# First expert item's token rows by one-hot matmuls; gate and residual broadcasts ahead of the logits

**Profile.** The page is one execution under the profiler, slowest core; times in us unless marked ns, Lnnn a source line. Parts: engine busy times, 40 slices in busy tenths (PEclk is TensorE's granted clock), DMA queues, the critical chain, the costliest instruction groups (busy, mean ns, idle before and its releaser), DMA issues.

```text
span 1794.9 us, 22062 instructions
## 1 busy us (share of the span) xinstructions
PE 1633.4 (91%) x8191; PEld 1307.6 (73%) x8191; DVE 1242.9 (69%) x1262; ACT 1015.9 (57%) x923; POOL 86.8 (5%) x126
## 2 busy tenths in 40 slices
PE   5699768999999997786879999999999999999993
PEld 3556446888788885664768888888888888888882
DVE  1635455655556656465478989898988888888884
ACT  2425733422221124467367868787877777787873
POOL 4001100010010010010010000000000000000000
PEclk8899979999999999897879999999999999999997
DMA  9366635553545554330389999999999999999995
GB/s 340 118 185 208 193 111 141 164 188 108 165 139 175 179 165 149 91 104 13 128 320 372 400 353 406 366 388 364 395 375 386 376 377 387 370 397 360 400 353 196
DMA packets 205334, 466.87 MB, mean 260 GB/s; under 512 B 10873, under 2 KB 110017, under 8 KB 205281
## 3 DMA queue, kind: packets, MB, share of 16 engines
q1 hardware_dynamic: 200240, 451.81, 69.8%
q0 software_dynamic: 4992, 14.32, 2.9%
q10 hardware_dynamic: 48, 0.01, 0.0%
HBM read 448.08 MB, written 18.02 MB: 260 GB/s over the span
## 4 chain that ended last, share of the span: by engine, by line
issue 50%; PE 37%; ACT 5%; DVE 4%; DMA 2%; SPq 1%; POOL 0%; POOLq 0%; ACTq 0%; DVEq 0%
PE bank L1396 31%; PE bank L1426 2%; DMA raw<-in_w_in 1%; PE bank L1386 1%; PE bank L1409 1%; SPq L441 1%; DVE rstd L961 1%; ACT w_hi L569 1%; PE bank L1491 1%; ACT h L637 1%; DMA glu_by_taps<-glu_rows 1%; DVE rec_conv L1049 0%; PE bank L1446 0%; PE bank L1500 0%; DVE w_lo L905 0%
## 5 line engine op out<-in xcount | busy, mean ns | idle before, releaser
L569 ACT ACTIVATE w_hi<-raw 128x2048 fp32r<-128x2048 f32 (+1 forms) x375 | 680.9, 1829 | 314.4 <-PE bank L1629 92.2
L1254 DVE TENSOR_TENSOR w_lo<-raw,w_hi 128x2048 fp32r<-128x2048 f32 (+1 forms) x317 | 678.9, 2169 | 101.2 <-ACT w_hi L569 101.2
L1396 PE MATMUL bank<-h_hi,w_hi 128*128 128x512 f32 (+1 forms) x736 | 288.6, 392 | 55.8 <-DVE h_lo L978 37.1
L1396 PE MATMUL bank<-h_hi,w_lo 128*128 128x512 f32 (+1 forms) x736 | 277.6, 377 | 0.0
L1396 PE MATMUL bank<-h_lo,w_hi 128*128 128x512 f32 (+1 forms) x736 | 277.5, 377 | 0.0
L1629 PE MATMUL bank<-w_hi,xe_hi 128*128 128x512 f32 x864 | 256.5, 378 | 1.5 <-DVE xe_lo L1286 1.5
L1629 PE MATMUL bank<-w_hi,xe_lo 128*128 128x512 f32 x864 | 252.3, 373 | 0.0
L1629 PE MATMUL bank<-w_lo,xe_hi 128*128 128x512 f32 x864 | 252.1, 373 | 0.0
L905 DVE TENSOR_TENSOR w_lo<-raw,w_hi 128x2048 fp32r<-128x2048 f32 (+1 forms) x58 | 130.2, 2252 | 140.2 <-ACT w_hi L569 140.2
L1396 PEld LDWEIGHTS bank<-h_hi,w_hi 128*128 128x128 f32 x736 | 144.3, 196 | 93.2 <-issue 45.1
L1629 PEld LDWEIGHTS bank<-w_lo,xe_hi 128*128 128x128 f32 x864 | 153.0, 189 | 30.0
(11 more groups left out here) (219 smaller groups left out, 1542.1 us busy)
## 6 DMA issues: line engine op xcount, KB each, us to landing
raw<-in_moe_w SPq DMA_DIRECT2D x250, 1024.0 KB, 7.8
raw<-in_moe_w SPq DMA_DIRECT2D x72, 768.0 KB, 5.8
raw<-in_w_mod SPq DMA_DIRECT2D x40, 1024.0 KB, 6.2
raw<-in_ffn_w SPq DMA_DIRECT2D x30, 1024.0 KB, 5.5
raw<-in_w_in SPq DMA_DIRECT2D x16, 1024.0 KB, 6.4
first_mod<-in_w_mod SPq DMA_DIRECT2D x8, 1024.0 KB, 19.8
raw<-in_w_out SPq DMA_DIRECT2D x8, 1024.0 KB, 6.1
x_by_slot<-zeros SPq DMA_DIRECT2D x12, 512.0 KB, 7.3
```

Of the source, the lines that this page charges most:

```text
L569: return nc.scalar.activation(dst, src, ACT.Copy, scale=scale)
L1254: inc(V.tensor_tensor(wl[s][:, 0:n], raw[i % NR][:, 0:n], wh[s][:, 0:n].bitcast(F32), ALU.subtract), "e_lo")
L1396: last = mm(dst, l_[:, w_], r_[:, k, sel], start=(n == 0), stop=(n == 3 * k_n - 1))
```

**Timings so far.**

| what | value |
|---|---|
| median of 3 runs | 1798.35 us (1797.59 to 1799.34) |
| the profiled execution's own time | 1796.68 us |
| its span | 1794.9 us, mean granted TensorE clock 0.953 |
| TensorE busy | 1633.4 us, 91% |
| VectorE, ScalarE busy | 1242.9 us (69%), 1015.9 us (57%) |
| last root of the norm, ScalarE, ends | 883.35 us |
| last instruction on `f_t` starts | 891.11 us, takes 0.41 |
| the first exponential starts | 893.70 us |
| the eight gate matmuls start, take | 899.17 us, 3.76 us (16 records) |
| cast of the item count starts | 903.81 us, takes 0.15 |
| load of the first item's rows issued | 910.85 us |

**Reference program.**

```python
def moe_swiglu(h, w_router, w1, w3, w2):
    logits = (h @ w_router).astype(jnp.float32)
    probs = jax.nn.softmax(logits, axis=-1)
    top_p, top_i = lax.top_k(probs, TOP_K)
    top_p = top_p / jnp.sum(top_p, axis=-1, keepdims=True)
    comb = jnp.sum(jax.nn.one_hot(top_i, N_EXPERTS, dtype=jnp.float32) * top_p[..., None], axis=-2)
    y = jnp.zeros_like(h)
    for e in range(N_EXPERTS):
        y = y + comb[..., e:e + 1] * swiglu(h, w1[e], w3[e], w2[e])
    return y
...
    # last layer: f_x = modulate(rmsnorm(x, norm2_g), sh2x, sc2x)
    x = x + g2x * moe_swiglu(f_x, ...)
    return rmsnorm(x, final_g)
```

**Modification.** Three parts. First, the rows of item 0 no longer come from the slots: VectorE takes each token's position in expert 0 and makes a one-hot matrix of it (`first_pick`, from a new constant `iota`, which is loaded early), and sixteen matmuls of `f_tok` with it write the transposed rows of item 0 straight into the two PSUM banks. Second, the gate matmuls, the residual transposes and ScalarE's copies of their results stand ahead of the logits and the exponentials, and no longer behind the routing. Third, the token transposes use banks 2 and 3 twice, so the second pair waits for the first pair's copies. The scatter stays, for the later items. In the diff below the sizes and the lists of names are left out.

```diff
@@ SyncE
                     inc(sp.dma_start(rt[:, :, :], moe_router[0].rearrange("(k p) e -> p k e", p=P)), "router_in", 16)
+                    inc(sp.dma_start(iota[:, :], consts[:, K_IOTA:K_IOTA + CAP]), "router_in", 16)
...
             sp.wait_ge(sem["scattered"], 4 * 16)
-            inc(sp.dma_start(xer[:, :], xs[0:CAP, :]), "x_rows_in", 16)
@@ ScalarE
             norm_root(1, 2, 1)
 
+            for h in range(2):
+                act.wait_ge(sem["g2_mm"], h + 1)
+                inc(copy(g2b[:, h * 512:(h + 1) * 512], bank[B_Y[h]][:, :]), "g2_out")
+            act.wait_ge(sem["xtok_tr"], 4)
+            act.wait_ge(sem["fT_done"], KD)
+            for f in range(4):
+                inc(copy(xtok[:, f // 2, (f % 2) * 512:(f % 2 + 1) * 512], bank[B_XTOK[f]][:, :]), "xtok_out")
             for t in range(2):
                 act.wait_ge(sem["route_step"], 4)
...
             e_hi(0, 0)
-            for h in range(2):
-                act.wait_ge(sem["g2_mm"], h + 1)
-                inc(copy(g2b[:, h * 512:(h + 1) * 512], bank[B_Y[h]][:, :]), "g2_out")
-            act.wait_ge(sem["xtok_tr"], 4)
-            for f in range(4):
-                inc(copy(xtok[:, f // 2, (f % 2) * 512:(f % 2 + 1) * 512], bank[B_TOK[f]][:, :]), "xtok_out")
             e_hi(0, 1)
@@ VectorE
             dve.wait_ge(sem["pos_mm"], 1)
+            dve.wait_ge(sem["router_in"], 32)
+            rsteps(V.tensor_copy(pos0[:, :], bank[0][:, 0:2 * NE].rearrange("p (t e) -> p t e", t=2)[:, :, 0]))
+            for t in two:
+                inc(V.tensor_scalar(pick[:, t, :], iota[:, :], pos0[:, t:t + 1], mask[:, t, 0:1], ALU.is_equal, ALU.mult), "pick_done")
@@ TensorE
             sums(S, KD, ones, SUMMED)
-            pe.wait_ge(sem["router_in"], 16)
+            for h in range(2):
+                pe.wait_ge(sem["gdiag_done"], 4 * h + 4)
+                for k in range(4):
+                    last = mm(bank[B_Y[h]][:, k * P:(k + 1) * P], ones, gdiag[:, 4 * h + k, :], start=True, stop=True)
+                inc(last, "g2_mm")
+            pe.wait_ge(sem["root_done"], ROOT[(1, 2)])
+            for f in (2, 3, 0, 1):
+                t = f // 2
+                if f < 2:
+                    pe.wait_ge(sem["g2_out"], f + 1)
+                for k in range(4):
+                    last = nc.tensor.transpose(bank[B_XTOK[f]][:, k * P:(k + 1) * P],
+                                               xT[:, 1, (f % 2) * 4 + k, t * P:(t + 1) * P], ident)
+                inc(last, "xtok_tr")
+            pe.wait_ge(sem["router_in"], 32)
             for k in range(KD):
...
+                if f >= 2:
+                    pe.wait_ge(sem["tok_out"], f - 1)
...
-            for h in range(2):
-                pe.wait_ge(sem["gdiag_done"], 4 * h + 4)
-                for k in range(4):
-                    last = mm(bank[B_Y[h]][:, k * P:(k + 1) * P], ones, gdiag[:, 4 * h + k, :], start=True, stop=True)
-                inc(last, "g2_mm")
-            for f in range(4):
-                t = f // 2
-                pe.wait_ge(sem["tok_out"], f + 1)
-                for k in range(4):
-                    last = nc.tensor.transpose(bank[B_TOK[f]][:, k * P:(k + 1) * P],
-                                               xT[:, 1, (f % 2) * 4 + k, t * P:(t + 1) * P], ident)
-                inc(last, "xtok_tr")
+            pe.wait_ge(sem["xtok_out"], 4)
+            pe.wait_ge(sem["tok_out"], 4)
+            pe.wait_ge(sem["pick_done"], 2)
+            for r in range(2):
+                for k in range(4 * r, 4 * r + 4):
+                    for t in range(2):
+                        last = mm(bank[B_T[r]][:, k % 4 * P:(k % 4 + 1) * P], ftok[:, t, k * P:(k + 1) * P], pick[:, t, :],
+                                  start=(t == 0), stop=(t == 1))
+                inc(last, "x_tr2")
...
-            pe.wait_ge(sem["xtok_out"], 4)
-            pe.wait_ge(sem["x_rows_in"], 16)
-            for r in range(2):
-                x_tr(r)
-            pe.wait_ge(sem["g2_out"], 2)
             pe.wait_ge(sem["items_done"], 2)
...
-                        pe.wait_ge(sem["x_rows_in"], x * 16 + 32)
+                        pe.wait_ge(sem["x_rows_in"], x * 16 + 16)
```

More of the change, by code:

```diff
@@ L149, in dit_kernel @@
     zeros, _, _ = sb("zeros", [P, P])
+    iota, _, _ = sb("iota", [P, CAP])
     mask32, _, _ = sb("mask32", [P, GC])
@@ L236, in dit_kernel @@
     jump, _, e3 = sb("jump", [P, NE], at=e3)
+    pos0, _, e3 = sb("first_pos", [P, 2], at=e3)
+    pick, _, e3 = sb("first_pick", [P, 2, CAP], at=e3)
     destf, _, e3 = sb("dest_f", [P, 2, 2, 2], at=e3)
@@ L248, in dit_kernel @@
     B_ROW, B_MT, B_ST = 4, 6, 7
-    B_TOK = (2, 3, 6, 7)
+    B_TOK = (2, 3, 2, 3)
+    B_XTOK = (4, 5, 6, 7)
     B_GATE = (5, B_ST)
@@ L259, in dit_kernel @@
         router_in logits_mm route_step route_exp pos_mm items_done tok_tr tok_out dest_done slots_zero scattered
-        xtok_tr xtok_out gdiag_done g2_mm g2_out x_rows_in x_tr2 xe_hi xe_lo
+        pick_done xtok_tr xtok_out gdiag_done g2_mm g2_out x_rows_in x_tr2 xe_hi xe_lo
         e_hi e_lo e_used e_silu e_prod g_tr e_gH e_gL y_act y_dve row_free y_last
@@ L366, in dit_kernel @@
     ROUTE_MASKS = 2 + 1 + 1 + 2 + 1 + 1 + 2 + 2 + 3 + 2 + 4 + 1
-    ROUTE_ALL = ROUTE_MASKS + 2 + 2 + 1 + 1 + 1 + 1 + 1 + 2 + 1 + 1 + 1 + 3 * MORE + 1
+    ROUTE_ALL = ROUTE_MASKS + 2 + 1 + 2 + 1 + 1 + 1 + 1 + 1 + 2 + 1 + 1 + 1 + 3 * MORE + 1
     def unit_src(kind, a, i):
```

**Effect.** The edit hardly moved the run time (-0.37%).

| | before | changed |
|---|---|---|
| median, 7 runs each | 1799.24 us (1796.37 to 1800.80) | 1792.14 us (1790.13 to 1793.94) |
| ratio to before | | 0.9963, 95% interval 0.9953 to 0.9973 |
| profiled execution, its time | 1796.68 us | 1791.42 us |
| its span | 1794.9 us | 1789.6 us |

The change made the kernel 7.1 us faster (0.37%); by the interval between 4.9 and 8.5 us. The profiled execution of the kernel before lies 2.6 us under its median and that of the changed kernel 0.7 us under, so the two profiles are only 5.3 us apart.

What follows compares the result with a forecast made beforehand. TensorE, full from the first expert matmul, was the bound. Item count about 905.7, splits to 910.3, count read (1.5) and subtractions (0.69 each) put that matmul at about 913.5, 4.5 earlier: 1794.0 us, range 1790.5 to 1798.2.

Steps and rivals of the forecast that it cites:

- Where the time is decided: Expert items: TensorE has no idle time and full clock from the first expert matmul; its 4.5 us earlier start reaches the end.
- The cost on the routing path: Routing ahead of item 0: exponential 1.2 us later, three new VectorE steps some 0.6, item count at 905.7 instead of 903.9.
- The table load: ScalarE ahead of the exponential: the load, 1.28 us and hidden before, should now stand behind the residual copies.
- The step that was mis-sized: VectorE between second split and row subtractions: reading the item count takes 1.5 us at most, estimated from a gap.
- The covered matmuls: TensorE ahead of item 0: sixteen one-hot matmuls, 0.47 us each at half clock, end by 909 and are covered.
- The way to a slower kernel: Logits held back 4 us, unit 7 issued at 918, preloaded units run out in item 0: about 1801.5 us; slower 0.08.

**Why the prediction was right, and where it was off.**

Two distances of the profile are used here. The start runs from the start of the last norm root on ScalarE ("the root": 882.87 us before, 884.06 in the changed kernel) to the first expert matmul (918.01 and 912.92). The items run from there to VectorE's last copy of `y_rows`.

The main cause of the measured 7.1 us is that the first expert item no longer takes its token rows through DRAM. Before, TensorE waited 8.9 us for that load, the last long wait ahead of expert matmuls that then run without a gap. The start shrank from 35.14 to 28.86 us, the items from 847.84 to 847.48. With the load from DRAM put back and all else as changed, the kernel took 1800.67 us, no faster than before; with the one-hot rows alone, and gate and residual in their old place, it took 1792.32 us, against 1792.14 for the whole change.

- **Where the time is decided.** The prediction said that TensorE is full behind the first expert matmul, so that an earlier start reaches the end whole. Nearly right: there is no wait of TensorE in the items of the changed kernel, and with the first splits delayed by 4.66 us on VectorE the start moved by 4.66 and the median by 4.9. But it also said that TensorE runs at the full clock from the first expert matmul on, from windows that begin only at 924 us, and this was wrong: the first expert matmuls ran at half clock in the kernel before (0.50 from 918 to 921 us) and in the changed one (0.51 from 912.9 to 916), so this all but cancelled between the two. Where they ran at full clock, with the one-hot rows alone, the items took 845.86 us.
- **The cost on the routing path.** It said that the residual copies and the load of the exponential's table on ScalarE delay the exponential by 1.2 us, and the new steps on VectorE the destinations by 0.6, 1.8 together. The trace has 1.3 and 2.0 (the item count's cast starts 22.9 us behind the root and not 20.9). Right. With the four residual copies behind the exponentials this cost went away and the start came 1.6 us earlier.
- **The table load.** The price taken from the trace before, 1.28 us, holds: 1.32 us lie between the end of the last residual copy (894.86) and the exponential (896.18). The Trainium skill, "ScalarE: Activation LUTs", section "What ACT_TABLE_LOAD costs", has 1283 ns for the load and about 1380 ns of drain besides. The trace agrees with the first figure; no such drain shows between the copy and the exponential here.
- **The step that was mis-sized.** It charged 1.5 us ("at most") for VectorE to read the item count between the second split and the subtractions for the rows. That term measured nothing: the splits end at 911.59 and the first subtraction starts at 911.51, overlapping. The gap from which it was estimated, 1.5 us ahead of the first expert matmul in the kernel before, was in truth TensorE's wait for the subtractions for the rows (`xe_lo`) themselves. The pair of subtractions took 1.28 us and not 1.5. Behind the root, the prediction put the first expert matmul at 30.6 us (913.5 less 882.87), and it came at 28.9: a gain of 6.3 us in the start where 4.5 was forecast. Hence 1792.14 us measured and 1794.0 forecast, inside the range. The rest of the distance between 7.1 us and the forecast gain lies in the items (0.4 us) and in the median that it started from: 1798.35 us in three runs, 1799.24 in seven.
- **The covered matmuls.** It said that the one-hot matmuls end by 909 and cost nothing. They ended at 908.22, in 5.38 us (0.34 each, where it had 0.47), before the splits on VectorE (911.59). Right, but owed to the new order: with the one-hot rows alone, they had to wait for the residual copies to free their banks, ran from 907.87 on and set the start at 31.9 us behind the root.
- **The way to a slower kernel.** It named one: the gate and residual matmuls hold the logits back by 4 us, and the weight unit behind the seven preloaded ones is issued so late that item 0 runs out of weights. Half of it came about. The eighth unit was issued 33.1 us behind the root, 2.4 later than before, and ScalarE then waited up to 3.24 us for weights. But the logits were not held back by 4 us: the work put ahead of them filled TensorE's gap, and the granted clock from 882 to 892 us was 1.00 (before: 0.79). The logits were copied 9.8 us behind the root, before 10.2. And the seven preloaded units bridged the late loads without a wait of TensorE.

What the new order is worth by itself, once the one-hot rows are in, is not resolved by the times (1792.14 and 1792.32 us). By the traces it makes the start 3.1 us earlier (28.86 against 31.93) and gives 1.6 us of that back, as the first expert matmuls then run at half clock. Its cost lies in the four residual copies ahead of the exponentials: with these alone put behind, the start came to 27.25 us and the median to 1789.18 us.

**What to carry to other kernels.**

If a stage starts at the maximum of several paths (here the rows through DRAM, one engine's copies, another engine's two operations), taking one away is worth only the distance to the next: the DRAM wait was 8.9 us and the start moved 6.3, and only 3.2 where gate and residual kept their old place and ScalarE's copies ended next. Measure such a change by distances from a fixed event close ahead of it, since what lies further ahead wanders here by 2.5 us, over a third of what is to be seen. Moving work into idle time of TensorE is free only on TensorE: the copies that drain it ran on ScalarE ahead of an exponential that all waited for, and they drew a hidden table load into the path with them.

**What the runs showed of the hardware.**

The granted clock at the start of item 0 followed from what TensorE had done just before. With 4.7 us of idle time ahead, the first two expert matmuls took 1.21 us and the clock was 0.51 of full for some 3 us. With the sixteen one-hot matmuls made twice, so that only 1.18 us of it stayed idle, they took 0.72 us, and so they did, at a clock of 1.00, with the one-hot rows alone, where 1.49 us of idle time stood behind the one-hot matmuls. But with 1.50 us of idle time behind only eight transposes, which followed 8.9 us of idle time, they took 1.22 us, in the kernel before. With the one-hot rows alone the fifth pair of expert matmuls started 1.58 us earlier behind the first than in the changed kernel, and the items took 845.86 us and not 847.48, so the half clock costs 1.6 us there. With TensorE kept busy the items took 846.70 us: 0.8 us of the 1.6 came back, and TensorE then waited 0.47 us behind late weights. The Trainium skill, "TensorE: Matmul & The Clock Gate", Part 1, says that the throttled clock is the default state and that activity releases it. These traces agree: 1.21 us behind 4.7 us of idle time, 0.72 us where most of that time was filled with matmuls.

A count read by the engine's sequencer cost the engine nothing here: in the changed kernel VectorE's subtraction for the rows starts at 911.51 us and the weight split ahead of it ends at 911.59, so there is no gap, although the read stands between them in the program.
